# SwiGLU's silu through tanh, with one more product on VectorE, in an eight-core decoder trunk

## The edit

ScalarE computes tanh(x/2) instead of silu(x). VectorE then multiplies (1 + tanh) by the gate's bank, in place in SIL, and only this product frees the bank; its second product takes in the factor 1/2. The copies of the saved halos into HN now stand ahead of the normalised rows instead of behind them. The store of the output states is issued ahead of the last tile's four output stores. Two semaphores are merged into const_set, so its wait values change. All order strings and FILLS are new; their text is left out here.

```diff
@@ the order strings @@
-PE_ORDER = ...
-ACT_ORDER = ...
-DVE_ORDER = ...
-FILLS = ...
+PE_ORDER = ...
+ACT_ORDER = ...
+DVE_ORDER = ...
+FILLS = ...
...
@@ freed @@
             if kind == "gate":
-                return silu_done[n], key[2]
+                return gated_done[n], key[2]
...
@@ ScalarE, ffn_up @@
-                    act.activation(out=SIL[:, n, 0:sz], in_=PS[:, banks.of["gate", n, v], 0:sz], func=AF.Silu).then_inc(silu_done[n], 1)
+                    act.activation(out=SIL[:, n, 0:sz], in_=PS[:, banks.of["gate", n, v], 0:sz], func=AF.Tanh, scale=0.5).then_inc(th_done[n], 1)
...
@@ VectorE, pre @@
+                if i == 1 and n == 0:
+                    dve.wait_ge(const_set, 3)
+                    dve.wait_ge(sc_saved, g)
+                    if g:
+                        dve.wait_ge(sc_mm[0], v_sc(g - 1, KC - 1, 2))
+                    dve.tensor_copy(HN[:, 0, :, 0:HALO], HSAV[:, 1, :, :]).then_inc(halo_done[0], 1)
+                    yield at + (n, 2)
                 for c in range(KC):
...
-                        dve.tensor_copy(HN[:, 0, :, 0:HALO], HSAV[:, 1, :, :]).then_inc(halo_done[0], 1)
                         dve.tensor_copy(HN[:, 1, :, 0:HALO], HN[:, 0, :, sz:HALO + sz]).then_inc(halo_done[1], 1)
...
@@ VectorE, ffn_up @@
-                    dve.wait_ge(silu_done[n], v)
+                    S = SIL[:, n, 0:sz]
+                    dve.wait_ge(th_done[n], v)
+                    dve.scalar_tensor_tensor(S, S, 1.0, PS[:, banks.of["gate", n, v], 0:sz], ALU.add, ALU.mult).then_inc(gated_done[n], 1)
+                    yield tag
+                    dve.wait_ge(gated_done[n], v)
                     dve.wait_ge(up_mm[n], v_up(g, L, j, 1))
...
-                    dve.tensor_tensor(act_of(n, j)[:, 0:sz], SIL[:, n, 0:sz], PS[:, banks.of["up", n, v], 0:sz], op=ALU.mult).then_inc(act_done[n], 1)
+                    dve.scalar_tensor_tensor(act_of(n, j)[:, 0:sz], S, 0.5, PS[:, banks.of["up", n, v], 0:sz], ALU.mult, ALU.mult).then_inc(act_done[n], 1)
...
@@ VectorE, early @@
+                    if n == 0:
+                        dve.wait_ge(const_set, 3)
+                        dve.wait_ge(rg_saved, g)
+                        dve.tensor_copy(HN[:, NTILE, :, 0:HALO], HSAV[:, 0, :, :]).then_inc(early_halo[0], 1)
+                        yield at
                     for c in range(KC):
...
@@ the queue of SyncE @@
+                        if parts == 4:
+                            sp.wait_ge(out_state, out_count.value)
+                            sp.dma_start(out=ostout[:, :, :], in_=OST[:, :, :]).then_inc(ost_out, 16)
+                            yield (0,)
                         for h in range(parts):
...
-                sp.wait_ge(out_state, out_count.value)
-                sp.dma_start(out=ostout[:, :, :], in_=OST[:, :, :]).then_inc(ost_out, 16)
-                yield (0,)
```

More of the change, by code:

```diff
@@ L55 @@
 PE_ORDER = (
[L56 to L71, removed]
@@ L72 @@
-    "170306050012030407061501101213141716151110121403171516130102010200010402050001041716121510111314071602050001030407020605"
-    "100103040702161511101314171612151110131417061205010003041716121511101314171612050100031417061215111013141716121511101314"
-    "170612151100030407160205010003040706120511101314"
+    "p0a2a3a0a1e4e5e6e7b2b3b0b1f4f5f6q7a2a3f4a0a1b2e5e6e4e7b3b0b1f5f6f4f7c2c3c0c1d2d3g5g6g4g7d0d105060407c0c102050603h4h7h5c0"
+    "c1h602d2d3g4g7g5g6d0d104h7h5h6h40200010307050604020001031715161417121510061104030702050006040113070205030006141117141211"
@@ new lines @@
+    "151317141016121115131714101612111513070410161201050317141016121115131714100602010503070400060201150307141016121105030704"
+    "000612011513171410061211050307140600020105030407060001120504020307000601040512171310121116040700051302040701100516131214"
+    "17111015061314161217101105040306070200p5041315111617131215011004060703a0a1020504160700a2a3161213111516141217101311151614"
+    "q2e710131115e6e7e410121316c0c1c2c31714b2g5g6b3g7g5b016b1d217d3f514f6f512d0f605h7030406050304h7d116h5a2a3h7140506101117e5"
@@ new lines @@
+    "e6a2e4e710a30115c2c30614c0c1b2g7g5g4b3g710010605b0f417b11203060514070200f6f5d201f4d307101615d2d3h4h701h6h500020314070605"
+    "010002131407061501100203040706010500120314171611151002131417161201050003140706020401050003070602040115000307060502040110"
+    "131716150003021417160105000312141716010500031214171611151013121417161105000302040706011500030214171611151013121417060105"
+    "001312141716111510130214071611151003121407060115030002040706050103000402170506070100030405021611171610111416070305000402"
@@ new lines @@
+    "010617031510141211161713051012151411171603020005010304p7021017161511101317061405010200030706050411a2a3a0a1171610111514q7"
+    "1610111215141716000102e5e4e7c0e60315020407c11610151301g612g4g5g610171114131512c0c11617b0b1b2b31415d216f7f4f500f701d304d0"
+    "d10512h7h613h70600010702h403a0a11516070412e5e603e7e4001115120607a0c2c3a11415c0c116b2b3g7b0g4g7b1g40205d007040306d1f5f7f4"
+    "f6020003h5h7h4h611d2d300150701040602030017050114160213101704151112060300171415111613100207040511020607030400050201061703"
@@ new lines @@
+    "040005070201061304000517121113161410151712111316141015071211131614101517121113161410050702010306040005070201030604101517"
+    "020103061410050712111316141015170211031604101517120113160400051701020306040007050102060304170005020701060403101215171610"
+    "111402070503060102071004151316111217101405131116151210170401030604020105000316171412111510160317040201050006030407021105"
+    "000603010417121510171216151310111714121615131011071412160513101117040206050310111714121615030001171412161503000107040206"
@@ L75 @@
+    "150310011714121605030001171412060513001117141216"
 )
 ACT_ORDER = (
[L77 to L84, removed]
@@ L85 @@
-    "000000000000011001101101110011111011001100000011000010101000110000001000000000011101100011001100100111111111111111101101"
-    "001001100111111110001111110010111111111111100110000000000000000110011111111"
+    "ppppzppeaaaaaqaaaaabqbfbbbqbbabbbqaaeaabaaaaafbbbbbbbbbcgcccch000000d00cc00000cccc00000ddddg0ccc0hcdd00ddddcccccdddd0ddd"
+    "0dd001101111011111111110110110110001010111111111101100111110000010000110000000000001100110110111110011111001101001001100"
+    "0000100011001000000100100000000100110011p11p11010pp0111101111111111110110110110qeq1a01111111aqq1aa1aaa1a1aagc1cccccbcccc"
@@ new lines @@
+    "bfbb1db10bb0bd0bb0ddhd1d0dad1ddaae1aaaaaaa1c0gccccccc0bcc1bf0010bb0bbbbbdb1hdd0ddd0ddd11d0000000000001111000010011100000"
+    "000000000001100110111100011111111111111111100100100011000010101010011001111111000000000011111000000001111110011001101101"
+    "110011111001100011001100000010011011001000000000000000010011001111pp01110pp0111110111111111110110110110q0eq111qq1110a10a"
+    "aaaaaa1aa0c10c1ccccc1c1cc1g11f1bbbb0bbbbbbdddh1d000d0ddddd1a01aa0aaaaa1aa0e1gcccc1fc0bccccc00000000bbbbbbdb0000bb00ddddh"
@@ L87 @@
+    "dd00ddd10010000100000000011100010011101101100111100111111111111011110110101011000001001111111101111111000000010000000010"
+    "000111100110011001101101110011111001101001000011000000101111000000100000000000010110001111011010001111111111111111011010"
+    "101100011010111111110110011110011000100001100000000111111000011001111111111"
 )
 DVE_ORDER = (
-    "zzpppppppppaaaaaaaabbbbbbbbeaaaaaaaaqqqqqqqqebbbbbbbbeefccccccceceefffffefddddddddeeeffcfceffccccccggggggh0q00g0000ddddd"
-    "ddd00000000hhgggghhhhhh0hh0hg0001110110101000111111110001111111111100111111000000100011110000100001100000000010100100100"
@@ L91 @@
[L91 to L98, removed]
@@ L99 @@
-    "00111111110001111100111111111000100000110011111111"
+    "pzzpppppppppaaaaaaaaebbbbbbbbeeeeeaaaaaaaafbbbbbbbqqbqqqqqqeffcccccceefcfcefffffeeffddddddddgqccc0cccc00cggggg0000dddddd"
+    "ddhg00000000hhhhhggg00hgg00hhhhh0000000011100111100001110011011100101001100111111111111111111110011100011111111111000000"
+    "000001111110000000001000110000000000000110110100110100001100001100011011000010000100011111110110011000011111001000111000"
+    "1111ppp111100p11010pppp00ppp001ppp110011110aa0aaa0a011111111aa0101q0011qq11q1111111111qqq11qq11qqq11e1cccccccc1eebbbbbbb"
@@ new lines @@
+    "b1eee1gdddddddd11gg0g0gg00f001qff01faaaaaa0aa011hf11fhhhhh101ecccccccce1eb0bbbb1b0bbg00eeegg11g00gg01000dddd0ddd0d1fff11"
+    "fff00h00hhhhh00010000000110000111100000000111100100100100000000111001100111000011001101000111000011110000111111111111100"
+    "000000111111111110001111111100001000001100000000000001010001110111000011000011010111001000010011100100011111100010000111"
+    "110011110001000p111pp011110pp10110ppp00pppp01p0p110011110000111100111100qaqq11qa11aa11aaqqq1q1qqqq11aa1100110qccccc10eee"
@@ new lines @@
+    "ccccc100110011egee1111gg11g11ggbbbb1bbb1b1ddddd10f0dddddfffff11000000h00aaaaaaaah11001hhhh100e11ee00cccccccccceeeb1bbb1b"
+    "bbb100gdddddggggg0dddddf00fff1ffhhh0000hhh000100001100000000110010110110000110101000011100110011001000010000111111111111"
```

(46 more changed lines are left out.)

## The computation

```python
def _swiglu(x, wg, wu, wd):
    return (jax.nn.silu(x @ wg) * (x @ wu)) @ wd

def run_trunk(x, rg_conv_in, rg_h_in, sc_in):
    for i in range(DEPTH):
        hn = _rmsnorm(x, norm_mix_pre[i])
        if i % N_MIXERS == 0:
            m, cb, hT = _rglru_block(hn, ...)
        else:
            m, cb = _shortconv_block(hn, ...)
        x = x + _rmsnorm(m, norm_mix_post[i])
        f = _swiglu(_rmsnorm(x, norm_ffn_pre[i]), ffn_w_gate[i], ffn_w_up[i], ffn_w_down[i])
        x = x + _rmsnorm(f, norm_ffn_post[i])
```

## Baseline

| what | value |
|---|---|
| time, median of 3 runs | 1536.83 us (1513.91 to 1724.27) |
| the profiled execution's own time | 1514.91 us |
| its span on the slowest core | 1513.3 us (cores: 1505.6 to 1513.3) |
| TensorE matmul (PE) busy | 1453.4 us, 96% |
| VectorE (DVE) busy | 776.7 us, 51% |
| ScalarE (ACT) busy | 734.6 us, 49% |
| mean granted TensorE clock of that core | 0.989 |

### Its profile

The page is one execution under the profiler, slowest core; times in us unless marked ns, Lnnn a source line. Parts: engine busy times, 40 slices in busy tenths (PEclk is TensorE's granted clock), DMA queues, the critical chain, the costliest instruction groups (busy, mean ns, idle before and its releaser), DMA issues.

```text
span 1513.3 us, 24015 instructions; the slowest of 8 cores (1505.6 to 1513.3 us)
## 1 busy us (share of the span) xinstructions
PE 1453.4 (96%) x9410; PEld 920.0 (61%) x9410; DVE 776.7 (51%) x1362; ACT 734.6 (49%) x1251; POOL 158.7 (10%) x304
## 2 busy tenths in 40 slices
PE   4779999999999999999999999999999999999996
PEld 2445666665666666666666566666666666666664
DVE  4886321576753576532077586783542127763203
ACT  3887212445662587521244575895551133453122
POOL 2011110101011001011010101010101100101100
PEclk9989999999999999999999999999999999999998
DMA  9799792949686739879382968566959836585912
GB/s 180 127 145 154 119 160 43 155 66 159 129 140 100 111 68 185 181 112 154 57 140 45 184 128 140 84 116 136 177 105 160 130 60 109 86 138 89 153 25 89
DMA packets 48354, 183.01 MB, mean 121 GB/s; under 512 B 5360, under 2 KB 5488, under 8 KB 47728
## 3 DMA queue, kind: packets, MB, share of 16 engines
q0 software_dynamic: 43200, 157.31, 66.3%
q1 hardware_dynamic: 5040, 24.16, 4.8%
HBM read 329.58 MB, written 9.14 MB: 224 GB/s over the span
## 4 chain that ended last, share of the span: by engine, by line
PE 89%; DMA 5%; DVE 4%; ACT 1%; issue 1%; POOL 0%; SPq 0%; DVEq 0%; POOLq 0%; ACTq 0%
PE PS L140 89%; DMA WR<-wts 3%; DVE AR L140 2%; DMA Y<-xin 1%; DVE Y L140 1%; DVE X L140 1%; DVE HNT L140 0%; ACT AR L140 0%; DMA X<-xin 0%; ACT L140 0%; ACT RSTD L140 0%; POOL WR L150 0%; ACT SQ L140 0%; DVE G L140 0%; ACT Y L140 0%
## 5 line engine op out<-in xcount | busy, mean ns | idle before, releaser
L140 PE MATMUL PS<-HNT,WR 128*128 128x355 bf16 (+4 forms) x6144 | 963.8, 317 | 25.3 <-DMA WR<-wts 12.3
L140 PEld LDWEIGHTS PS<-HNT,WR 128*128 128x128 bf16 x6144 | 603.1, 98 | 372.8 <-issue 21.1
L140 PE MATMUL PS<-AR,WR 128*128 128x355 bf16 (+1 forms) x2304 | 360.4, 313 | 2.9 <-ACT AR L140 2.6
L140 DVE TENSOR_TENSOR AR<-SIL,PS 128x355 bf16<-128x355 f32 (+1 forms) x264 | 137.7, 524 | 360.2 <-PE PS L140 327.4
L140 PEld LDWEIGHTS PS<-AR,WR 128*128 128x128 bf16 x2304 | 222.8, 97 | 130.3 <-ACT AR L140 2.9
L150 POOL DMA_DIRECT2D WR<-wts x300 | 158.5, 530 | 1275.1 <-PE PS L140 1248.9
L140 ACT ACTIVATE SIL<-PS 128x355 f32<-128x355 f32 (+1 forms) x264 | 122.3, 467 | 346.1 <-PE PS L140 311.2
L140 ACT ACTIVATE SQ<-PS 128x355 bf16<-128x355 f32 (+1 forms) x192 | 90.8, 473 | 213.4 <-PE PS L140 200.2
L140 PE MATMUL PS<-G,WR 128*128 128x355 bf16 (+1 forms) x768 | 122.9, 317 | 4.4 <-ACT AR L140 4.4
L140 DVE TENSOR_TENSOR SQ<-SQ 128x710 bf16<-128x710 bf16 (+3 forms) x112 | 52.7, 473 | 144.6 <-ACT SQ L140 143.0
L140 ACT ACT_TABLE_LOAD x94 | 120.6, 1283 | 6.7 <-PE PS L140 3.4
(11 more groups left out here) (46 smaller groups left out, 427.8 us busy)
## 6 DMA issues: line engine op xcount, KB each, us to landing
WR<-wts POOLq DMA_DIRECT2D x300, 512.0 KB, 10.2
yout<-X SPq DMA_DIRECT2D x10, 710.0 KB, 10.9
Y<-xin SPq DMA_DIRECT2D x8, 710.0 KB, 9.3
HNT<-xin SPq DMA_DIRECT2D x4, 1420.0 KB, 13.7
X<-xin SPq DMA_DIRECT2D x4, 355.0 KB, 5.9
X<-xin SPq DMA_DIRECT2D x2, 710.0 KB, 13.7
yout<-X SPq DMA_DIRECT2D x4, 355.0 KB, 2.9
ostout<-OST SPq DMA_DIRECT2D x1, 408.0 KB, 3.2
```

Of the source, the lines that this page charges most:

```text
L140: ins = make(*args, **kw)
```

## Timing with the edit

Slower: a run takes 0.73% more time than it did.

The changed kernel takes 1523.87 us (median of 16 runs, 1520.83 to 1689.52); the kernel before takes 1513.81 us in the same comparison (median of 16 runs; the 1536.83 us of the first table is the median of only three of them). The ratio is 1.0073, with a 95% interval of 1.006 to 1.0086: slower by some 11 us. Executions in which a whole die ran at a lower clock are left out of all ratios, so ratios are compared here and not medians.

The account below looks back on a forecast made before the run. TensorE was taken as the bound in the feed-forward stages. Some 4 us at the start, about 0.5 us at the end and 1 to 2 us from table loads made about 6 us off 1514.9: 1509 us, range 1495 to 1528.

Parts of the forecast that it names:

- the main part: Gated feed-forward stages: one more VectorE product per unit changes no time, since TensorE is the bound and VectorE and ScalarE have slack.
- the ends: Start and end of the run: the places where the time can move, some 4 us and about 0.5 us gained.
- a unit gives TensorE about 5 us of matmuls between: Feed-forward units: the gate's bank is held some 0.6 us longer, covered by about 5 us of TensorE matmuls between.
- The early halos and the new order: First 80 us, where TensorE is idle 28.7 us: they may give back some 4 us.
- VectorE's added time: VectorE: 264 products of 575 ns make 152 us, the up multiply 13 us more; busy time from 777 to about 940 us.
- The state store ahead of the last output stores: End of the run: stored first, the state store, which takes 0.38 us to issue, leaves about 0.5 us.
- The table loads: ScalarE: part of its 94 loads of 1.28 us goes if tanh shares a table; some 1 to 2 us may come.
- The strongest way to the other side: Added pass delays banks or activations; TensorE stops about 0.13 us at 264 units, 34 us, about 1548 us; slower by over 2%: 0.06.

## Review

### Why the prediction was wrong

The kernel became slower by 0.73%, and a small gain was forecast: 1509 us with 1495 to 1528. The time of 1523.87 us lies in the range, but on the wrong side of the kernel before. That is owed to the width of the range; the reasoning had no such loss in it.

The step that failed: the prediction held that the main part of the change is worth nothing, since VectorE and ScalarE have slack under TensorE on the mean, and that only the ends can move the time. The new order of work was given a term at the start alone, about 4 us gained. What it does in the middle of the run was put at nothing, with no reason beyond the mean load.

The main cause, which stands in the place of that nothing: the new order lets two engines reach pieces that wait for a transfer before it has landed, and puts what TensorE needs behind them. ScalarE reaches the squares of the next group's reloaded rows, and VectorE reaches the residual addition that may only overwrite X once it is stored, while those transfers are still under way. Engines take their pieces in order, so what TensorE needs stands still behind them. On a core of 1521.1 us TensorE was idle 12.0 us in the three stretches concerned (near 360, 620 and 855 us), against 3.2 us on the same core before. With these transfers cut to a quarter the changed kernel took 0.9967 of the time before instead of 1.0073, a gain of 16 us; the kernel before gained 0.08% from the same cut, which can't be told from nothing. Cutting the reload alone gave back about 8 us, cutting the stores alone about 5 us.

Not all of these stops are new. Near 360 us core 0 lost 2.9 us before and 3.5 us after, and by 590 us it had done as many matmuls in both kernels; core 7, which did not stop there, was by then 52 matmuls ahead of the same core before (3527 against 3475), so the stop kept a gain away. The loss of core 0 against the kernel before lies near 620 us, where VectorE came to the addition 15.8 us after the store was issued (22.1 us before), and near 855 us, where the load got no less time but TensorE's bank was emptied only behind both squares.

Step by step:

- "VectorE has room for one more product in the FFN, so the main part is worth nothing." In the dense stretch from 900 to 1100 us TensorE was still busy 196.6 to 199.3 of 200 us, and most of what the worst core lost there was a wait for weights; so the room was there. But the mean load of VectorE was not the question: what counts is what stands ahead of the product in VectorE's queue. On core 0 TensorE waited once for a bank freed by that product, 4.1 us, behind an addition that waited 5.35 us for a store. Nor is the product free in general: with tanh and the product, but the order strings of before, the kernel took 1525.12 us, the same 0.73% more, with nine waits of TensorE for the product, 6.6 us on the core read; how much of that hangs on where the products were put in stays open.
- The product was to be covered because a unit gives TensorE about 5 us of matmuls between. That is too much: a unit is sixteen matmuls, and at 199.74 us for 1314 of them these take 2.4 us. The outcome did not hang on it.
- The early halos and the new order were to gain about 4 us at the start. TensorE's idle time in the first 80 us did fall, from 30.4 to 24.9 us on core 0, but the granted clock fell as well, from 0.91 and 1.00 in the two halves to 0.87 in both, and the matmuls that it had done by 80 us were 274 in both kernels. Nothing was gained by then.
- VectorE's added time was put at 165 us and came to 134 us (776.7 to 910.6): both products took 522 to 525 ns, not the 575 ns of the group that they were sized by, which also reads a column of ROWS.
- The state store ahead of the last output stores was put at 0.5 us; the end behind the last addition became about 1.2 us shorter on core 0.
- The table loads were to bring 1 to 2 us; they went from 94 to 89, and no gain can be seen. With silu instead of tanh, and without the product, the new order takes 130 loads and 1.0139 of the time of the kernel before.
- The strongest way to the other side, 0.13 us lost at each of 264 units, did not come about; the loss sits in a few stops of 1 to 4 us.

Some things stay open. The same program waited little on core 7, where the first square of the reloaded rows could start 8.1 us after the load was issued, and longer on core 0, where it started at 11.7 us; why transfers take longer on some cores wasn't tried. Nor was an order tried that keeps all data and moves the waiting pieces later. What the product costs under an order fitted to it, apart from transfers, is bounded only from one side: with the transfers cut, the whole change is no slower than the kernel before with the same cut (0.9967 against 0.9992).

### What to carry to other kernels

When work moves between engines, look in the new queue for the pieces that wait for a transfer, and ask what will stand behind them when the transfer is late: a bank freed there is as late as the transfer. An order of work is a forecast of transfer times, so compare, in the trace, the time from each issue to its first use with the slack of the order; here the order before reached the addition 22 us after the store was issued, and on one core already waited 0.25 us for it, so there was no room for the 15.8 us of the new order. Look too at how many such waits stand between two pieces that free a bank: near 855 us it was two instead of one. On several cores the slowest one counts: the new order fitted the fastest core (1501.1 us), missed on the others, and the kernel was slower.

### What the runs showed that was not expected

A stop of TensorE can cost more than its length. The granted clock of core 0 after, around the stop of 4.10 us that ended at 625.19 us:

```profile
618.00:622.00 4.00, 3.10 (x21) 1.77 (x18) 0.00 (x0) 0.27 (x1) 0.00 (x0) 1.00 1.01 199
622.00:626.00 4.00, 0.81 (x3) 0.44 (x4) 2.90 (x4) 1.26 (x1) 0.00 (x0) 0.69 0.99 159
626.00:630.00 4.00, 4.00 (x15) 2.05 (x14) 3.97 (x5) 1.13 (x4) 0.00 (x0) 0.50 1.01 170
630.00:640.00 10.00, 10.00 (x66) 6.39 (x65) 5.23 (x11) 6.08 (x9) 0.00 (x0) 0.98 0.12 24
```

The clock went from 1.00 (2.4 GHz) to 0.50 (1.2 GHz) and back: 29 matmuls took 7.08 us, 244 ns each, where 48 took 7.48 us, 156 ns each, in the batch that began at 613.62 us, before the stop. That is 2.6 us on top of the 4.1 us. The Trainium skill, page "TensorE: Matmul & The Clock Gate", Part 1, gives half rate as the state after idling and full rate as the busy one. The trace agrees: from 626 to 630 us it shows the lower level, 0.50, and before the stop the upper one, 1.00. The shorter stops of 0.86 and 1.96 us between 360 and 368 us left the clock at 1.00.
